# Mixer A's gate products as rounded products with stacked parts, made by VectorE behind the convolution

## What was changed

The gate weights are placed so that each head's two gate matrices stand side by side for all 128 rows, once for the high part of the input and once, in the other 64 rows, for the low part. ScalarE rounds these weights to their high part once, VectorE subtracts for the low part once. In each round VectorE makes, behind the convolution, for each head a 128-row operand: the rounded convolution in 64 rows and the remainder in the other 64. TensorE then does two rounded matmuls per head (high weights, low weights) into one PSUM bank, where the two gates of a head stand in the two halves of the partitions. ScalarE takes each sigmoid in two halves of 64 partitions, some of them from the other half. The convolution comes one step earlier in VectorE's order, and the first round's gates move from ahead of step 22 into its middle. Eight more small transfers bring the weights in.

```diff
-CONST_ALL = 16 * 18
+CONST_ALL = 16 * 26
@@ SyncE: weights of the gates
-                for n, src in enumerate((gates_a, gates_x, poolw)):
-                    for h in range(2):
-                        const(gsel[HD * h:HD * h + HD, c, n, HD * h:HD * h + HD], src[2 * c + h])
+                for h in range(2):
+                    for rows in (slice(0, HD), slice(HD, P)):
+                        for n, src in enumerate((gates_a, gates_x)):
+                            col = HD * (n ^ h)
+                            const(gsel[rows, c, h, col:col + HD], src[2 * c + h])
+                    const(gsel[HD * h:HD * h + HD, c, 2, HD * h:HD * h + HD], poolw[2 * c + h])
@@ TensorE
-                pe.wait_ge(s_axc, n + 1)
-                for what in (0, 1):
+                if n == 0:
+                    pe.wait_ge(s_gwl, 1)
+                pe.wait_ge(s_gxl, n + 1)
+                for h in (0, 1):
                     if n:
-                        pe.wait_ge(s_agev, 2 * n - 1 + what)
-                    pe.matmul(PS[:, 6 + what, 0:BLK], gsel[:, n // NB, what, :], axc[:, n % 2, :], start=True, stop=True).then_inc(s_agp, 1)
+                        pe.wait_ge(s_agev, 2 * n - 1 + h)
+                    out, x = PS[:, 6 + h, 0:BLK], conv_hl[:, h, :]
+                    pe.matmul(out, gate_w[:, 0, n // NB, h, :], x, start=True, stop=False)
+                    pe.matmul(out, gate_w[:, 1, n // NB, h, :], x, start=False, stop=True).then_inc(s_agp, 1)
...
-                if j - 1 in A_AT:
+                if A_AT.get(j - 1):
                     a_gates(A_AT[j - 1])
...
-                project(j, p_taus(j, 1))
+                project(j, p_taus(j, 1), gates=0 if A_AT.get(j - 1) == 0 else None)
@@ ScalarE
-                act.activation(ar[:, :], PS[:, 6, 0:BLK], ACT.Sigmoid, bias=pv[:, c, PBA:PBA + 1]).then_inc(s_agev, 1)
+                act.activation(ar[0:HD, :], PS[0:HD, 6, 0:BLK], ACT.Sigmoid, bias=pv[0:HD, c, PBA:PBA + 1])
+                act.activation(ai[0:HD, :], PS[HD:P, 6, 0:BLK], ACT.Sigmoid, bias=lam[HD:P, c, 6:7]).then_inc(s_agev, 1)
                 act.wait_ge(s_agp, 2 * n + 2)
-                act.activation(ai[:, :], PS[:, 7, 0:BLK], ACT.Sigmoid, bias=pv[:, c, PBX:PBX + 1]).then_inc(s_agev, 1)
-                wait_apart(act, s_agev, 2 * n + 1)
+                act.activation(ar[HD:P, :], PS[HD:P, 7, 0:BLK], ACT.Sigmoid, bias=pv[HD:P, c, PBA:PBA + 1])
+                act.activation(ai[HD:P, :], PS[0:HD, 7, 0:BLK], ACT.Sigmoid, bias=lam[0:HD, c, 6:7]).then_inc(s_agev, 1)
+                wait_apart(act, s_agev, 2 * n + 2)
...
+            def gate_w_hi():
+                for m in s_t1st:
+                    act.wait_ge(m, 16 * NB)
+                act.activation(gate_w[:, 0, :, :, :], gsel[:, :, 0:2, :], ACT.Copy).then_inc(s_gwh, 1)
...
                     act.wait_ge(s_lam, 3)
+                    gate_w_hi()
@@ VectorE
+            own.up(dve.tensor_copy(lam[0:HD, :, 6], pv[HD:P, :, PBX]))
+            own.up(dve.tensor_copy(lam[HD:P, :, 6], pv[0:HD, :, PBX]))
...
-                if n >= 2:
-                    dve.wait_ge(s_agp, 2 * n - 2)
                 conv(axc[:, n % 2, :], x, b, c, PCW, 4, BUFA, pv[:, c, PCB:PCB + 1])
                 if b == NB - 1:
                     collect(c, SO_A, x, BUFA)
-                dve.sem_inc(s_axc, 1)
+                a_conv_parts(n)
+            def gate_w_lo():
+                dve.wait_ge(s_gwh, 1)
+                dve.tensor_tensor(gate_w[:, 1, :, :, :], gsel[:, :, 0:2, :], gate_w[:, 0, :, :, :].bitcast(F32), ALU.subtract).then_inc(s_gwl, 1)
+            def a_conv_parts(n):
+                if n:
+                    dve.wait_ge(s_agp, 2 * n)
+                own.up(dve.tensor_copy(conv_hl[0:HD, 0, :], axc[0:HD, n % 2, :]))
+                op(dve.tensor_copy(conv_hl[HD:P, 1, :], axc[HD:P, n % 2, :]))
+                for h, rows, low in ((0, slice(0, HD), slice(HD, P)), (1, slice(HD, P), slice(0, HD))):
+                    ins = dve.tensor_tensor(conv_hl[low, h, :], axc[rows, n % 2, :], conv_hl[rows, h, :].bitcast(F32), ALU.subtract)
+                ins.then_inc(s_gxl, 1)
...
-            for j in range(NB * GRP + 1, N_P):
-                if j in A_AT:
-                    a_conv(A_AT[j])
+            gate_w_lo()
+            for j in range(NB * GRP, N_P):
+                if j + 1 in A_AT:
+                    a_conv(A_AT[j + 1])
```

More of the change, by code:

```diff
@@ L316, in build @@
                 dx = sb("d_x", [P, 2, LASTW + BUFP + DECB * (BUFP + DECT)], F32, f)
[L317 to L320, removed]
+                with ExitStack() as g:
+                    d1 = sb("d_sum_a", [P, LASTW + BUFP + DECB * (BUFP + DECT)], F32, g)
+                    d2 = sb("d_sum_b", [P, LASTW + BUFP + DECB * (BUFP + DECT)], F32, g)
+                    d5 = sb("d_mean", [P, BLK], F32, g)
+                    d6 = sb("d_out", [P, BLK], F32, g)
+                with ExitStack() as g:
+                    gate_w = sb("gate_w_hi_lo", [P, 2, 2, 2, P], F32R, g)
+                    conv_hl = sb("a_conv_hi_lo", [P, 2, BLK], F32R, g)
         with ExitStack() as e1:
@@ L454, in build @@
         s_mzero = sem("gate_weights_zeroed")
-        s_axc, s_agp, s_agev, s_aact, s_amade = sem("a_conv_made"), sem("a_gates_done"), sem("a_gates_evacuated"), sem("a_act_done"), sem("ya_made")
+        s_gwh, s_gwl, s_gxl = sem("gate_w_hi_made"), sem("gate_w_lo_made"), sem("a_conv_hi_lo_made")
+        s_agp, s_agev, s_aact, s_amade = sem("a_gates_done"), sem("a_gates_evacuated"), sem("a_act_done"), sem("ya_made")
         s_bmade = sem("yb_made")
@@ L849, in turn_back, with project @@
                 ins.then_inc(s_bt, 1)
-            def project(j, amid=(), turned=()):
+            def project(j, amid=(), turned=(), gates=None):
                 p, b = P_STEPS[j]
@@ L863, in project @@
                             turn_v(V_AT_STEP[j])
+                        if gates is not None:
+                            a_gates(gates)
                         for tau in amid:
@@ L1892, in d_mix @@
                 every, low, high = slice(0, P), slice(0, HD), slice(HD, P)
+                if n == 0:
+                    dve.wait_ge(s_agp, 4 * NB)
                 wider(d1, x, 1, every)
```

## The program it belongs to

```python
def rglru(xc, h0, wa, ba, wx, bx, lam):          # xc: width-4 causal convolution of xa, plus a bias
    xh = xc.reshape(B, T, N_HEADS, HEAD_DIM)
    r = sigmoid(einsum('bthi,hij->bthj', xh, wa).reshape(B, T, W_GROUP) + ba)
    i = sigmoid(einsum('bthi,hij->bthj', xh, wx).reshape(B, T, W_GROUP) + bx)
    log_a = -RGLRU_C * r * softplus(-lam)
    a = exp(log_a)
    b = sqrt(-expm1(2.0 * log_a)) * (i * xc)
    h = scan of h[t] = a[t] * h[t-1] + b[t]      # then ya = h * gelu(ga)
```

## The kernel as it stood

| what | value |
|---|---|
| time, median of 3 | 2454.24 us |
| the profiled execution | 2453.47 us, span 2451.9 us, granted clock 0.997 |
| PE busy | 2410.5 us (98%) |
| DVE busy | 1587.5 us (65%) |
| ACT busy | 1287.9 us (53%) |
| chain that ended last | PE 92%, DVE 3%, ACT 2% |
| gate matmuls (line 909) | 40 records, 512 ns in the median, 135.5 to 271.6 us |

### One profiled run, no edit

One profiled execution on the slowest core, in us unless ns is written; L12 is line 12 of the kernel. 1 busy time (PEld: TensorE's weight loads), 2 busy tenths in 40 slices (PEclk: granted clock), 3 DMA queues, 4 the chain that ended last, 5 costly groups with the idle time before them and its releaser, 6 DMA issues.

```text
span 2451.9 us, 36722 instructions
## 1 busy us (share of the span) xinstructions
PE 2410.5 (98%) x13263; PEld 2330.7 (95%) x13263; DVE 1587.5 (65%) x2234; ACT 1287.9 (53%) x1981; POOL 242.4 (10%) x526
## 2 busy tenths in 40 slices
PE   7999999999999999999999999999999999999998
PEld 7999999999999999999999999999999999999998
DVE  7535662656777787777778777757755665863335
ACT  5466523545656745556555566554445555444432
POOL 0011320200101100111100011000122130000000
PEclk9999999999999999999999999999999999999999
DMA  8434554533444434444443443433566674343332
GB/s 256 152 110 140 165 170 131 168 120 127 160 126 157 130 117 140 131 149 141 122 131 124 130 146 115 133 115 117 173 192 183 203 238 140 117 136 120 112 115 86
DMA packets 141526, 351.64 MB, mean 143 GB/s; under 512 B 20625, under 2 KB 64146, under 8 KB 141218
## 3 DMA queue, kind: packets, MB, share of 16 engines
q1 hardware_dynamic: 128994, 312.88, 40.2%
q0 software_dynamic: 12352, 36.42, 4.7%
HBM read 300.11 MB, written 49.12 MB: 142 GB/s over the span
## 4 chain that ended last, share of the span: by engine, by line
PE 92%; DVE 3%; ACT 2%; issue 1%; DMA 1%; SPq 0%; DVEq 0%; ACTq 0%
PE PS L1133 21%; PE PS L1135 21%; PE PS L1134 21%; PE PS L871 5%; PE PS L869 5%; PE PS L870 5%; PE PS L939 2%; PE PS L961 1%; PE PS L960 1%; PE PS L929 1%; PE PS L1023 1%; PE PS L930 1%; PE PS L1053 1%; PE PS L1011 1%; PE PS L909 1%
## 5 line engine op out<-in xcount | busy, mean ns | idle before, releaser
L1433 ACT ACTIVATE w_hi_lo<-w_raw 128x1024 fp32r<-128x1024 f32 x240 | 253.0, 1054 | 282.8 <-PE PS L1135 276.7
L1133 PE MATMUL PS<-a_hi,w_hi_lo 128*128 128x416 f32 x1080 | 385.0, 356 | 1.9 <-DVE a_lo L2185 1.9
L1135 PE MATMUL PS<-a_hi,w_hi_lo 128*128 128x416 f32 x1080 | 378.9, 351 | 0.0
L1134 PE MATMUL PS<-a_lo,w_hi_lo 128*128 128x416 f32 x1080 | 378.1, 350 | 0.0
L1986 DVE TENSOR_TENSOR w_hi_lo<-w_raw,w_hi_lo 128x1024 fp32r<-128x1024 f32 x240 | 292.7, 1220 | 57.2 <-ACT w_hi_lo L1433 54.9
L1133 PE MATMUL PS<-h_hi,w_hi_lo 128*128 128x416 f32 x824 | 294.3, 357 | 0.0
L1135 PE MATMUL PS<-h_hi,w_hi_lo 128*128 128x416 f32 x824 | 289.8, 352 | 0.0
L1134 PE MATMUL PS<-h_lo,w_hi_lo 128*128 128x416 f32 x824 | 288.9, 351 | 0.0
L2013 DVE TENSOR_TENSOR h_lo<-h_full,h_hi 128x416 fp32r<-128x416 f32 x160 | 94.6, 592 | 224.1 <-ACT h_hi L1448 223.9
L1133 PEld LDWEIGHTS PS<-a_hi,w_hi_lo 128*128 128x128 f32 x1080 | 202.8, 188 | 5.4 <-DVE a_lo L2185 2.8
L1134 PEld LDWEIGHTS PS<-a_lo,w_hi_lo 128*128 128x128 f32 x1080 | 203.3, 188 | 2.1
(11 more groups left out here) (334 smaller groups left out, 5206.4 us busy)
## 6 DMA issues: line engine op xcount, KB each, us to landing
w_raw<-w_all SPq DMA_DIRECT2D x380, 512.0 KB, 3.5
proj_scratch<-stage SPq DMA_DIRECT2D x70, 208.0 KB, 2.0
k_rows<-kv_out SPq DMA_DIRECT2D x80, 128.0 KB, 4.1
v_hi_lo<-v_scratch SPq DMA_DIRECT2D x40, 256.0 KB, 4.3
x_scratch<-x_full SPq DMA_DIRECT2D x20, 416.0 KB, 2.7
x_residual<-x_scratch SPq DMA_DIRECT2D x5, 1664.0 KB, 7.8
pages<-ck SPq DMA_DIRECT2D x64, 128.0 KB, 2.2
pages<-ck POOLq DMA_DIRECT2D x64, 128.0 KB, 2.6
```

The lines of the kernel that those rows point to most:

```text
L1133: pe.matmul(out, w_h, mh_[:, k, :], start=(g == 0), stop=False)
L1134: pe.matmul(out, w_h, ml_[:, k, :], start=False, stop=False)
L1135: ins = pe.matmul(out, w_l, mh_[:, k, :], start=False, stop=(g == KT - 1))
L1433: act.activation(halves(w_hi(n)), raw_halves(n), ACT.Copy).then_inc(s_wh, 1)
```

## Measured

Change in run time: +0.33%.

| | before | after |
|---|---|---|
| time, median | 2454.22 us (6 runs) | 2462.40 us (6 runs, 2460.59 to 2465.66) |
| ratio, 95% interval | | 1.0033 [1.0022, 1.0044] |
| profiled execution | 2453.47 us, span 2451.9 us | 2465.66 us, span 2464.0 us |
| granted clock, mean | 0.997 | 0.994 |
| PE / DVE / ACT busy | 2410.5 / 1587.5 / 1287.9 us | 2412.1 / 1607.3 / 1301.4 us |

What follows compares the result with a forecast made beforehand. The prediction took TensorE to bound the kernel, with no wait at the gates. It summed 2454.2 - 6.4 (gate matmuls) + 0.9 (wait in round 0) = 2448.7 us, range 2446.0 to 2453.0 us.

Steps and rivals of the forecast that it cites:

- The saving of 0.64 us in each of ten rounds: TensorE at the mixers' gates: four rounded matmuls, 0.76 us, replace float32 products of 1.40 us; 6.4 us in all.
- The cost of the new work: Per round, beside the path: VectorE's two copies and two subtractions, 2.2 us; ScalarE's two more sigmoids, 1.1 us.
- The wait in the first round: Round 0: operands ready near 138.6 us, middle of step 22 at 137.8 us; TensorE waits about 0.9 us.
- the sentence on round 4: Ahead of round 4's gates, 3.3 us of new work and 1.3 us earlier arrival nearly fill the slack; nothing added.
- The rival that was named: Operands late in rounds 4 and 9: TensorE waits 2 us each, longer in round 0; 2453 us, no own chance.

## Review

### Why the prediction was wrong

**The main cause.** The parts of the convolution lengthened a loop over several engines that the prediction did not see. On VectorE, the end of a round releases its store, that store releases the loads into the same buffers, these the next convolution but one, and behind this stand the parts and the next round's end. With the parts a turn of it took 16.1 us in the mean, against 14.4 us for TensorE's round. Being late added up over the rounds, until TensorE waited for its operands: 9.4 us in six rounds. With the load of the convolution's input taken off the store (a wait of its own, and issued one projection step earlier) and all work kept, the kernel took 2449.4 us instead of 2462.4 us, and the waits of all rounds but the first were gone. With the parts made in the first round alone, so that later rounds multiply old operands, it took 2449.1 us.

**The saving of 0.64 us in each of ten rounds** held. The four rounded matmuls cost 0.77 us where the two float32 products cost 1.40 us. With the loop cut, the 2449.4 us lie 0.7 us from the forecast of 2448.7 us, which bears out the rest of the sum.

**The cost of the new work** was sized well: 2.2 us forecast and measured for the parts on VectorE. ScalarE's four half sigmoids, 0.6 us apart, added some 1.4 us to a round where 1.1 us were forecast. They are not what cost the time: with two full sigmoids instead, which mix up the gates of some channels, the kernel still took 2461.3 us.

**The wait in the first round** was forecast as 0.9 us and was 0.67 us by the profile, a delay of 0.83 us, in the middle of projection step 22 as said.

**The step that failed** is the sentence on round 4: new work and an earlier TensorE "use up almost all of that slack, so I add nothing". It compared 3.3 us of new work and 1.3 us of earlier arrival of TensorE with the 5.1 us that lay before between the end of that round's convolution and its gates. The 1.3 us do not follow from the prediction's own terms (four rounds at 0.64 us less 0.9 us are 1.7 us, and the trace has 1.6 us), but that alone would not have used up the slack. What failed is that the new work was counted once: the step took the convolution's start in that round as given, apart from one round's new work. But that start hangs on the end of an earlier round, which the parts had already delayed. Measured from the last matmul of projection step 21, just ahead of mixer A's first gates, the convolution of round 4 started 3.8 us later than before (0.9 us where the parts were made in the first round alone), and its own parts came on top: its operands were ready 6.1 us later, not 3.3 us. In the trace of before the row of the convolution's load was there to read: VectorE waited for transfers ahead of seven convolutions, 27.4 us in all, and the code lets the load wait for the store of two rounds before. In place of one tight round there were five with a wait after the first, 1.3 us or less in rounds 6 to 8, 2.5 us in round 4 and 3.5 us in round 9.

**The rival that was named**, rounds 4 and 9 waiting 2 us each and 2453 us, named two of the right places and the wrong size; the longer wait in round 0 that it also had did not come. Two terms were missing: the other rounds, and the clock. Behind the waits of 2.5 and 3.5 us a matmul took 0.35 us from start to start instead of 0.19 us, which cost 4.25 us, counted over the slow matmuls. So the balance between the same two points of the program is 10.4 us of delay by waits, plus 4.25 us by the clock, less 6.3 us saved: 8.35 us, beside 8.2 us between the medians. The clock's part is read from the trace; no run changed it alone.

**The step ahead of the convolution** was not priced. It helped: with the convolution put back in its old place the kernel took 2467.0 us, 4.6 us more, since the convolution of round 5 then stood behind a weight split that waited 10.2 us for ScalarE.

### What to carry to other kernels

Before adding work to an engine with idle time, follow each of its waits back: where a load waits for a store of the same buffers, and the store for this engine's own earlier round, the engine is in a loop, and new work is slack only as long as a whole turn stays shorter than the round of the engine that bounds the kernel. Ask of every load what it really has to wait for. Here the convolution's input waited for the store of a result only because two loads shared a wait; with its own wait and an earlier place in GpSimd's order, and no more memory, the change is worth 4.8 us instead of costing 8.2 us. The Trainium skill, "Perfetto Trace Analysis", section "Optimization Strategy", says that gaps which repeat on the engine that should be full can mean too little memory for the next tile; this trace agrees in part: behind TensorE's gaps stood loads that waited for a pair of buffers (6.01 us of VectorE's time ahead of one convolution), but no further buffer was needed, only an earlier load into the one that was free.

### What the runs showed of the hardware

- A wait of TensorE can cost more than itself. Behind waits of 2.52 and 3.48 us the granted clock was 0.79 and 0.69 in the windows around them, with matmuls at 0.35 us from start to start, and the slow matmuls cost 1.64 and 2.61 us. Behind the waits of 1.34 and 1.20 us it stayed at 1.00 (203 to 275 us). Behind 2.52 us TensorE first ran its gate matmuls at 0.19 us; in the run with full sigmoids, behind a wait of 2.73 us, it was slow at once (0.34 us between the gate matmuls at 197.50 and 197.84 us).
- A sigmoid over 64 partitions and 416 columns took 0.61 us, as one over 128 partitions took 0.60 us. So halving the partitions doubled ScalarE's time for the same elements.
- VectorE's cast of 64 x 416 elements from float32 to the rounded type took 0.37 us, its subtraction with the same shape 0.59 us.
